# A two-layer hybrid decoder trunk: keys' tiles ahead of values' in each layer's head, eight square buffers, the first weights loaded ahead of x, and seven projections among the samples' attention

## The edit

In each layer's head the three key groups come first and the three value groups after them. The evacuation of the third tile moves behind the first two query groups, and the three turns of the values and the park behind the third. In layer 0, ACT makes all three tiles' halves before any squares; in both layers the late squares of tiles 1 and 2 follow the root of tile 0. The squares of an input norm (and of the last norm) get eight buffers in the place of the queries, `sqr0`; the feed-forward's norm keeps its two. SP loads the first weight unit ahead of x and the constants after it, and GpSimd no longer waits for the constants before the first splits; outside the feed-forward's loop the split has two scalings of 512 columns and no product with ones. Seven projections stand among the samples' attention in place of four: one ahead of it, two between scores and norm and one between turn and values of each head group; 21 instead of 24 (and a last turn) remain for the prompt's slots.

```diff
-SQR = 2
+SQR, SQR0 = 2, 8
@@ schedule
+    z = [("z", u, tt) for u in (U_SK, U_SV) for tt in range(NTT)]
     if l == 0:
-        steps += [("halves", 0), ("squares", 0, 0), ("halves", 1), ("halves", 2)]
-    z = [("z", u, tt) for tt in range(NTT) for u in (U_SK, U_SV)]
-    steps += z[:3] + [("stat", 0)] + z[3:5] + [("stat", 1), z[5], ("stat", 2)]
-    if l == 0:
-        steps += evacuated(0) + [("squares", 1, 0)] + evacuated(1) + [("squares", 2, 0)] + evacuated(2)
+        steps += [("halves", tt) for tt in range(NTT)] + [("squares", 0, 0)]
+        steps += z[:5] + [("stat", 0), z[5], ("stat", 1)]
+        steps += evacuated(0) + [("squares", 1, 0), ("squares", 2, 0)] + evacuated(1)
     else:
-        steps += [("squares", 1, LATE)] + evacuated(0) + [("squares", 2, LATE)] + evacuated(1) + evacuated(2)
-    steps += [("turn_v", U_SV, 0), ("turn_v", U_SV, 1), ("park",)]
-
-    held = [("turn_v", U_SV, NTT - 1)]
-    for u in range(U_SQ, U_GK):
+        steps += z[:2] + [("stat", 0)] + z[2:4] + [("stat", 1)] + z[4:]
+        steps += evacuated(0) + [("squares", 1, LATE), ("squares", 2, LATE)] + evacuated(1)
+    q = U_SQ
+    steps += project(q, 0) + project(q, 1) + [("stat", 2)] + evacuated(2) + project(q, 2)
+    steps += [("turn_v", U_SV, tt) for tt in range(NTT)] + [("park",)]
+    for u in range(U_SQ + 1, U_GK):
         for tt in range(NTT):
-            steps += project(u, tt) + held
-            held = [("keep",)] if (u, tt) == (U_SQ + 1, NTT - 1) else []
+            steps += project(u, tt)
+        if u == U_SQ + 1:
+            steps.append(("keep",))
...
-    steps.append(("turn_k",))
+    steps += [("turn_k",)] + rest[0]
     for g in range(2):
-        steps += [("dec_scores", g)] + rest[2 * g] + [("dec_norm", g), ("dec_turn", g)] + rest[2 * g + 1]
-        steps += [("dec_values", g)]
+        a, b, c = rest[1 + 3 * g:4 + 3 * g]
+        steps += [("dec_scores", g)] + a + b + [("dec_norm", g), ("dec_turn", g)] + c + [("dec_values", g)]
     items = 2 * NCH
-    first = done = 4
+    first = done = 7
@@ the squares' buffers
+    def square_slot(a):
+
+        if a < NADDED:
+            return sqr0[:, a % SQR0, :], a - SQR0 + 1
+        return sqr[:, (a - NADDED) % SQR, :], a - SQR + 1 if a >= NADDED + SQR else 0
+    sqr0 = at("sqr0", r_qs, [P, SQR0, TW])
@@ SP's first loads
+            load(0, U_SK)
             for k in range(2):
                 kk = slice(KC // 2 * k, KC // 2 * (k + 1))
                 sp.dma_start(x[:, kk, cols(0)], x_t[:, kk, cols(0)]).then_inc(x_in[k], 16)
                 if k == 0:
-                    load(0, U_SK)
                     sp.dma_start(par[:, 0:NPARAM], params[0]).then_inc(L[0].par_loaded, 16)
-                    sp.dma_start(const[:], consts).then_inc(set_up, 16)
+            sp.dma_start(x[:, :, cols(1)], x_t[:, :, cols(1)]).then_inc(x_in[2], 16)
             load(0, U_SV)
-            sp.dma_start(x[:, :, cols(1)], x_t[:, :, cols(1)]).then_inc(x_in[2], 16)
             sp.dma_start(x[:, :, cols(2)], x_t[:, :, cols(2)]).then_inc(x_in[3], 16)
+            sp.dma_start(const[:], consts).then_inc(set_up, 16)
@@ GpSimd
-                nc.gpsimd.tensor_tensor(w_hi[:, s, 0:SUB], w_raw[:, s, 0:SUB], c_("ones")[:, 0:SUB],
-                                        ALU.mult)
-                nc.gpsimd.tensor_scalar(w_hi[:, s, SUB:UNIT // 2], w_raw[:, s, SUB:UNIT // 2], 1.0, 0.0,
+                first = SUB if looped else 0
+                if looped:
+                    nc.gpsimd.tensor_tensor(w_hi[:, s, 0:first], w_raw[:, s, 0:first], c_("ones")[:, 0:first],
+                                            ALU.mult)
+                nc.gpsimd.tensor_scalar(w_hi[:, s, first:UNIT // 2], w_raw[:, s, first:UNIT // 2], 1.0, 0.0,
                                         ALU.mult, ALU.add)
...
-            pool.wait_ge(set_up, 16)
             unit(0, U_SK)
             unit(0, U_SV)
+            pool.wait_ge(set_up, 16)
...
                     if u - RING < U_SQ:
-                        pool.wait_ge(S.head_full, HEADS - 1 + (u - RING - U_SK))
+                        pool.wait_ge(S.head_full, head_done(u - RING, NTT - 1))
```

More of the change, by code:

```diff
@@ L212, in group_numbers, with rope_takes @@
     return table, n
+def rope_takes(steps):
+    return [s for s in steps if s[0] == "take" and (s[1] == U_SK or U_SQ <= s[1] < U_GK)]
 def count_before(steps, kind, step):
@@ L453, in head_bank, with head_done @@
         return 2 * tt + (u - U_SK)
+    def head_done(u, tt):
+        return NTT * (u - U_SK) + tt + 1
     def slot(l, u):
@@ L529, in _, with split @@
         def _(pool):
-            def split(l, u, loads, high):
+            def split(l, u, loads, high, looped=False):
                 S = L[l]
@@ L566, in add @@
                     nc.gpsimd.tensor_tensor(sums[tt][:, 0:width(tt)], sums[tt][:, 0:width(tt)],
-                                            sqr[:, a % SQR, 0:width(tt)], ALU.add).then_inc(S.sq_added, 1)
-            pool.wait_ge(set_up, 16)
+                                            square_slot(a)[0][:, 0:width(tt)], ALU.add).then_inc(S.sq_added, 1)
             unit(0, U_SK)
             unit(0, U_SV)
+            pool.wait_ge(set_up, 16)
             for tt in range(NTT):
@@ L603, in _ @@
                         pool.wait_ge(S.acc_full, i * FF_GROUPS + (G_FF + before[j]))
-                        split(l, u, i * (16 * FF_UNITS // RING) + 16 * (u // RING + 1), i * FF_UNITS + (u + 1))
+                        split(l, u, i * (16 * FF_UNITS // RING) + 16 * (u // RING + 1), i * FF_UNITS + (u + 1),
+                              looped=True)
                 sums_of = L[l + 1] if l + 1 < DEPTH else F
@@ L703, in _ @@
                         open_group(g)
-                        pe.wait_ge(S.roped, NTT)
+                        pe.wait_ge(S.roped, rope_takes(steps).index(("take", U_SK, NTT - 1)) + 1)
                         nc.tensor.transpose(bank(g)[:, 0:P], ks[:, SEQ - P:SEQ], c_("ident"))
@@ L981, in square @@
                     else:
-                        if a >= SQR:
-                            act.wait_ge(S.sq_added, a - SQR + 1)
-                        dst = sqr[:, a % SQR, 0:w]
+                        dst, done = square_slot(a)
+                        if done > 0:
+                            act.wait_ge(S.sq_added, done)
+                        dst = dst[:, 0:w]
                     nc.scalar.activation(dst, x[:, k, cols(tt)], ACT.Square).then_inc(S.squares, 1)
@@ L1293, in _ @@
                 S, GROUP, steps = L[l], GROUPS[l], STEPS[l]
+                roping = rope_takes(steps)
                 chain = [0]
@@ L1333, in _ @@
                             dst = ks[:, cols(tt)] if u == U_SK else qs[:, u - U_SQ, cols(tt)]
-                            turn = tt if u == U_SK else NTT * (1 + u - U_SQ) + tt
+                            turn = roping.index(s)
                             if turn > 0:
```

4 lines of the change are left out of this document (3 added, 1 removed).

## What the kernel has to compute

```python
h = _rmsnorm(x, norm_attn)
gq, gk, gv, ga, gg, sq, sk, sv = split(h @ w_in)
o_gla = gated_linear_attention(gq, gk, gv, ga)    # 4 heads, key 64, value 128
qs, ks = _rope(sq, pos), _rope(sk, pos)           # 8 query heads, 2 key heads of 64
o_swa = windowed_attention(qs, ks, sv, sinks)     # window 128, sink logit per head
x = x + concat([o_gla, o_swa]) @ w_o
h = _rmsnorm(x, norm_ffn)
x = x + (silu(h @ w_gate) * (h @ w_up)) @ w_down
```

## Where the time went without the edit

| what | us |
|---|---|
| median of 3 runs (2587.31 to 2590.4) | 2588.01 |
| the profiled execution | 2587.97 |
| its span, first to last instruction | 2585.9 |
| PE busy in it | 2458.6 |
| DVE / POOL / ACT busy | 1217.6 / 948.2 / 525.0 |

### Profiler output for the unedited kernel

The page is one execution under the profiler, slowest core; times in us unless marked ns, Lnnn a source line. Parts: engine busy times, 40 slices in busy tenths (PEclk is TensorE's granted clock), DMA queues, the critical chain, the costliest instruction groups (busy, mean ns, idle before and its releaser), DMA issues.

```text
span 2585.9 us, 38830 instructions
## 1 busy us (share of the span) xinstructions
PE 2458.6 (95%) x15280; PEld 2363.0 (91%) x15280; DVE 1217.6 (47%) x2301; ACT 525.0 (20%) x1184; POOL 948.2 (37%) x1413
## 2 busy tenths in 40 slices
PE   6999889999999999999988998899999999999997
PEld 5886878999999999999987777789999999999997
DVE  4646585333343434334565567752343333333435
ACT  4025334220000000000320453342100000000002
POOL 6222112643333434343552212135434333343435
PEclk8999998999999999999998999999999999999999
DMA  4200101111111111111131001021111111111112
GB/s 164 94 25 25 41 17 69 58 43 48 49 41 49 41 49 42 48 49 41 59 124 36 25 26 41 20 83 50 41 50 44 45 49 41 49 41 49 41 48 76
DMA packets 47234, 130.96 MB, mean 51 GB/s; under 512 B 4288, under 2 KB 21888, under 8 KB 46336
## 3 DMA queue, kind: packets, MB, share of 16 engines
q1 hardware_dynamic: 38208, 110.91, 13.2%
q10 hardware_dynamic: 8928, 18.71, 2.0%
HBM read 117.18 MB, written 14.45 MB: 51 GB/s over the span
## 4 chain that ended last, share of the span: by engine, by line
PE 84%; DVE 8%; ACT 3%; POOL 2%; issue 2%; DMA 0%; DVEq 0%; SPq 0%; POOLq 0%; ACTq 0%; PEldq 0%
PE acc L621 16%; PE acc L622 16%; PE acc L623 16%; PE pair_a L621 7%; PE pair_a L622 7%; PE pair_a L623 7%; PE single L622 3%; PE single L621 3%; PE single L623 3%; POOL sums L566 1%; PE pair_b L775 1%; PE single L786 1%; ACT edec L1157 1%; PE pair_a L763 1%; DVE st L1546 1%
## 5 line engine op out<-in xcount | busy, mean ns | idle before, releaser
L535 POOL TENSOR_TENSOR w_hi<-w_raw,const 128x32 fp32r<-128x32 f32 x186 | 51.9, 279 | 1504.8 <-PE acc L623 872.2
L543 POOL TENSOR_TENSOR w_lo<-w_raw,w_hi 128x256 fp32r<-128x256 f32 x744 | 551.2, 772 | 15.5
L621 PE MATMUL acc<-h_hi,w_hi 128*128 128x384 f32 (+1 forms) x1200 | 409.2, 341 | 33.2 <-POOL w_lo L543 23.2
L622 PE MATMUL acc<-h_lo,w_hi 128*128 128x384 f32 (+1 forms) x1200 | 397.7, 331 | 0.0
L623 PE MATMUL acc<-h_hi,w_lo 128*128 128x384 f32 (+1 forms) x1200 | 396.3, 330 | 0.0
L621 PE MATMUL acc<-f_hi,w_hi 128*128 128x384 f32 (+1 forms) x1056 | 343.6, 325 | 3.1 <-PEq L906 3.1
L622 PE MATMUL acc<-f_lo,w_hi 128*128 128x384 f32 (+1 forms) x1056 | 341.3, 323 | 0.0
L623 PE MATMUL acc<-f_hi,w_lo 128*128 128x384 f32 (+1 forms) x1056 | 340.1, 322 | 0.0
L621 PEld LDWEIGHTS acc<-h_hi,w_hi 128*128 128x128 f32 x1200 | 233.5, 195 | 50.1 <-POOL w_lo L543 21.3
L1644 DVE TENSOR_TENSOR silu_g<-acc,sums 128x384 f32<-128x384 f32 x132 | 69.2, 525 | 410.5 <-PE acc L623 397.9
L1244 ACT ACTIVATE silu_g<-silu_g 128x384 f32<-128x384 f32 x132 | 65.7, 499 | 889.7 <-DVE silu_g L1644 889.7
(11 more groups left out here) (236 smaller groups left out, 4729.3 us busy)
## 6 DMA issues: line engine op xcount, KB each, us to landing
w_raw<-units SPq DMA_DIRECT2D x186, 512.0 KB, 3.5
park<-x ACTq DMA_DIRECT2D x2, 2640.0 KB, 17.8
x<-park ACTq DMA_DIRECT2D x2, 2640.0 KB, 9.8
y_t<-x SPq DMA_DIRECT2D x4, 768.0 KB, 3.5
rope<-tables SPq DMA_DIRECT2D x2, 1056.0 KB, 9.2
s<-state_in ACTq DMA_DIRECT2D x4, 512.0 KB, 5.5
state_s<-s SPq DMA_DIRECT2D x2, 1024.0 KB, 5.6
x<-x_t SPq DMA_DIRECT2D x2, 768.0 KB, 5.5
```

Source lines behind the costliest of these rows:

```text
L535: nc.gpsimd.tensor_tensor(w_hi[:, s, 0:SUB], w_raw[:, s, 0:SUB], c_("ones")[:, 0:SUB], ALU.mult)
L543: low = nc.gpsimd.tensor_tensor(w_lo[:, s, a:a + LOW], w_raw[:, s, a:a + LOW], w_hi[:, s, a:a + LOW].bitcast(f32), ALU.subtract)
L621: nc.tensor.matmul(out, wh, hi, start=first, stop=False)
L622: nc.tensor.matmul(out, wh, lo, start=False, stop=False)
```

## Measured

The kernel needs nearly the same time, 0.42% less.

| | median, us | range, executions | ratio to before [95% interval] |
|---|---|---|---|
| before, same chip | 2589.95 | 2587.31 to 2594.58, 8 | |
| changed kernel | 2578.82 | 2574.86 to 2581.5, 8 | 0.9958 [0.9947, 0.9969] |
| before, another chip | 2590.02 | | |
| changed kernel again | 2576.96 | 2576.55 to 2581.85, 5 | 0.9951 [0.9937, 0.9964] |

A forecast was written before the change was run, and what follows sets the result against it. The prediction took PE's waits and low clock as the bound. Samples' attention -16.6, prompts' attention +1.4, head of layer 0 +7.7 and head of layer 1 -5.0 sum to -12.5: 2575.5 us, range 2571 to 2580.

The forecast's parts named there:

- What bounds: Whole kernel: PE busy 2458.6 of 2585.9 us, so gains lie in 127 us of standstill and in low clock.
- the unit prices: PE costs: 11.6 us per projection unit at full clock, about 1.7 us per restart at the low clock.
- Samples' attention: Samples' stage, both layers: seven projections shorten waits, -8.3 us per layer, -16.6 for two, bounds -18.4 and -13.
- sinks and packing: Samples' attention: DVE's negated sinks and packed queries take 1.42 us, part of a 2.2 us PE wait.
- Prompts' attention: Prompts' stage: losing three projections as cover costs +1.4 us for both layers, bounds -1 and +23.2.
- half: Rival: prompts' attention gives back 4 us or layer 0's adds end 3 later; near 2581 (-7), chance 0.17.
- no change: Rival: prompts' attention gives back 11 to 13 us; near 2587, chance 0.09.
- slower: Rival: the whole projection cover was needed in the prompts' attention; near 2597 (+9), chance 0.05.
- Head of layer 0: Layer 0's head: third tile's evacuation behind query takes makes PE wait and restart; +7.7 us, bounds +2 and +9.5.
- Head of layer 1: Layer 1's head: the 6.98 us wait for the values' split goes, a new 5.9 wait comes; -5.0 us.
- The rival with the faster adds: Layer 0's head: eight buffers let adds run at 0.5 us, ending 8 earlier; near 2567, sharing chance 0.17.
- The rival without restarts: Heads and samples' stage: new waits bring no clock restart; near 2569 (-19), sharing chance 0.17.

The follow-up runs named there:

- the first load alone: Kernel before with only the first weight unit loaded ahead of x, constants later, splits without the product by ones; 2583.88 us, ratio 0.9983.
- four other runs: Changed kernel repeated, with its samples' part undone, with the normalisation moved, and with two squares' buffers; layer 0 to the turn of the keys 117.84 to 120.12 us.
- the run with all four edits: Changed kernel with third tile's evacuation ahead of the queries, normalisation and packing ahead of takes, low halves ahead of tile 0's squares; 2543.3 us, ratio 0.9821.
- the two halves: Kernel before with the seven projections alone, 2569.31 us; changed kernel with the samples' attention as before, 2593.13 us.
- the two-buffer run: Changed kernel with two buffers instead of eight for the input norm's squares; 2578.96 us, ratio 0.9961.

## Review

### Why the total came out, and which steps did not

**The total: near, in part by luck.** The errors of the ledger's rows are +1.9, +1.7 and +4.0 one way and -2.9, -0.8, -1.5 and -3.0 the other. They are 7.6 and 8.2 us and cancel, and a row that was in no term is among them.

**What bounds, and the unit prices: held.** The gain came where PE stood still. The prices of a projection (11.6 a unit) and of a restart (1.2 and 2.0 in the windows of 36.10 and 36.86 against 34.86; charged 1.7) held.

**Samples' attention: the size held, two of its terms did not.** Forecast -8.3 per layer against the stage of before with 11.6 added; measured, with the ledger's cuts, 47.7 and 44.6 against 54.4 and 54.3, so -6.6 and -9.8, mean -8.2. The wait ahead of the scores became 1.04, not 2.2. The mis-sized term is sinks and packing, charged at 1.42 from the earlier trace rows. DVE's timeline in the kernel before and then in the changed one:

```profile
110.00 0.69 DVE L1410 TENSOR_SCALAR par<-par 128x10 f32<-128x10 f32 x1
110.72 0.70 DVE L1413 COPY dq<-qs 128x128 f32<-128x128 f32 x1
...
120.80 0.56 DVE L1391 TENSOR_TENSOR kg<-acc,x 128x384 f32<-128x384 f32 x1 [1.29 <-PE acc L645]
121.28 0.16 DVE L1434 TENSOR_SCALAR par<-par 128x10 f32<-128x10 f32 x1
121.48 0.23 DVE L1437 COPY dq<-qs 128x128 f32<-128x128 f32 x1
```

They took 0.69 and 0.70 and take 0.16 and 0.23. In the earlier trace rows GpSimd was busy for 1.33 of the 1.42 us; here its split ended at 120.80, ahead of both. The wait for the normalisation, forecast at 1.7 in each group, is 1.91. The restart was charged at half in each layer; it came whole in layer 0 (clock 0.93) and not at all in layer 1 (1.00), behind the same waits.

**Prompts' attention: the sign was wrong.** I had charged +1.4 for both layers on the ground that it loses cover; it gained 2.2 per layer beyond the 11.6 that moved out, 4.4 in all, outside my lower bound of -1. The waits for the probabilities fell from 9.1 in 8 to 5.0 in 6, where I expected 9 to 12; those for ACT's copies behind them rose (single L808, 7.3 in 8, from 3.8 in 4), so that PE's waits are alike in sum (6.4 and 6.2 in layer 0). What differs most is the clock: 0.98 before, with a low stretch behind a wait of 2.4, and 1.00 after, with no wait over 1.2:

```profile
163.90:306.51 142.61, 136.10 (x897) 110.77 (x896) 88.92 (x161) 71.64 (x219) 29.98 (x43) 1.00 0.09 29
```

The kernel with the first load alone shows what cover and clock are each worth. It has all 24 projections there and, in layer 0, its wait of 2.05 was not followed by the low clock. In layer 1 it was. The windows of its prompts' attention, layers 0 and 1:

```profile
146.34:305.28 158.94, 147.82 (x970) 122.25 (x969) 94.94 (x177) 72.83 (x220) 33.27 (x49) 1.00 0.10 34
1416.49:1576.87 160.38, 149.30 (x969) 122.88 (x969) 94.96 (x177) 72.95 (x220) 33.28 (x49) 0.98 0.10 34
```

158.94 - 11.6 is 147.3, and the changed kernel has 147.3 and 147.2. So the cover that was taken out cost nothing at all. The 2.2 per layer are a restart that the old order usually has in this stage and the new one did not, and some 0.5 less of waiting (161.11 - 149.41 of before's window is 11.7 without PE, 11.1 in the first of these, 11.2 in the changed kernel's). The step that failed is the one that priced the lost cover (+1.4) and left the clock of this stage out. The runs give no ground to its upper bound, +23.2, and to the rivals that rest on it (half, no change, slower): every kernel with 21 items takes 147.2 to 147.8, those with 24 take 158.9 to 161.1.

**Head of layer 0: the mechanism held, the size was short.** Forecast +7.7 with an upper bound of +9.5; measured +9.6, and 11.3 to 13.5 in four other runs. PE's first matmul came at 8.95 (forecast near 9), the wait at the turn of values 2 is 5.48 (5.9), and from the first query group to the next unit it is 20.75 (20.7: 6.0 + 4.2 + 10.1 + 0.4). DVE's timeline there, from the second query group's release on:

```profile
69.33 2.26 DVE L1363 TENSOR_TENSOR tmp_b<-acc,rope 32x384 f32<-32x384 f32 x4 [0.79 <-PE acc L645]
...
72.70 0.76 DVE L1342 TENSOR_TENSOR rope<-rope,sums 128x576 f32<-128x576 f32 x1
...
76.72 1.85 DVE L1363 TENSOR_TENSOR tmp_b<-acc,rope 32x288 f32<-32x288 f32 x4
78.58 0.46 DVE L1365 TENSOR_TENSOR tmp_b<-acc,rope 128x288 f32<-128x288 f32 x1
```

No idle time stands between them, and PE goes on at 79.10. What was short is the part ahead: the first query group at 58.95 and not at 57. I had the keys end at 26.3 and they ended at 28.3, since I charged the last tile's halves at 0.6 to 0.86 and most of them came 1.17 apart, beside adds that I had not set beside them; statistic 0 and the adds inherit this (39.45 for 37.1), and 15.04 for 14.8 is the rest. In the four other runs the low clock behind these halves' waits adds some 2 us that no term had. The adds kept their 1.14 spacing and the bubble went, as forecast.

**Head of layer 1: held.** No wait of 7.0; from the feed-forward's end to the next unit 44.0 (1293.54 to 1337.54; forecast 43.1, before 49.8), with a wait of 5.45 at the turn and a restart of 2.0 behind it.

**The rest: not in the sum.** The last stage cost 4.0, and the change is not what it came from: the run with all four edits, which has the same code there, takes 1002.1 in it, as the kernel before does (1002.2). The windows of the first 130 us of the gated attention, kernel before, layers 0 and 1:

```profile
310.46:440.46 130.00, 114.70 (x754) 102.77 (x755) 100.61 (x247) 54.45 (x100) 24.14 (x34) 0.95 0.11 39
1583.69:1713.69 130.00, 115.79 (x756) 103.84 (x756) 101.09 (x247) 54.39 (x100) 24.41 (x34) 0.93 0.11 39
```

and the same of the changed kernel:

```profile
311.18:441.18 130.00, 116.10 (x758) 103.84 (x760) 101.19 (x247) 54.37 (x100) 22.77 (x30) 0.93 0.11 39
1566.58:1696.58 130.00, 117.87 (x733) 105.57 (x734) 98.42 (x242) 52.13 (x96) 19.52 (x24) 0.88 0.11 39
```

The same steps run at 0.88 to 0.95 of the clock, without order between kernels and layers. From 0.95 to 0.88 the time at the low level grows from 13 to 31 us of 130 (twice the missing share); at half speed 18 us of it cost up to 9. So two traces can differ by several us in stages that are alike, which is why the ledger goes by stages. That this is also what the medians of the two halves miss was not shown.

**The rival with the faster adds** is refuted by the two-buffer run. The rival without restarts is not what happened: both 5.5 us waits were followed by the low clock (0.95 and 0.93 in the windows behind them), and taking them out gave 18 to 20 us by the medians for 11 us of waits (by the stages of the two heads 14 to 17). The Trainium skill (TensorE: Matmul & The Clock Gate, HAM oscillation) says that such waits in matmul work throw the clock back each time; for these two the trace agrees.

### What to carry to other kernels

Where all engines follow one written order, moving work "into the shade" of PE also moves it on the in-order engine that does the rest of that step: add up that engine's queue from the last release to the next one that PE needs, and put the step into a stall that exists already. A start that is 5 us earlier is worth what the first shared event behind it (here the first statistic) moves, so look at how many groups a new order puts ahead of that event. Split a compound change by stages and by edits: here one edit gave 22 us, and one cost some 18 and hid the 10 to 11 of a third. And where the parts' medians do not add up to the whole, say so: here 6 to 8 us stay unexplained.

### What the runs showed of the hardware that was not expected

- Low halves on DVE beside GpSimd's adds go one per add (1.17 us apart); 16 take 14.18 with adds beside the last five or six and 10.39 without. The adds keep their pace (8.07 and 7.96 for seven). The split does not: in the changed kernel its four subtractions take 3.97 beside the halves and 2.77 when they run mostly ahead of them.
- Tiny DVE instructions suffer too: 0.16 and 0.23 us alone, 0.69 and 0.70 for the same two beside a busy GpSimd.
- The same waits of PE are sometimes followed by the low clock and sometimes not: samples' attention at 0.93 in layer 0 and 1.00 in layer 1 behind the same waits of 1.0 and 1.9, 0.79 and 1.00 in the same 9.1 us behind the keys of layer 0, in two executions of one kernel, and 0.88 to 0.95 in the gated attention, whose order no edit touched.
